# Second attention of a fused two-block kernel: the order in which a step turns probability tiles and computes scores

**Trace summary.** One profiled execution on the slowest core, in us unless ns is written; L12 is line 12 of the kernel. 1 busy time (PEld: TensorE's weight loads), 2 busy tenths in 40 slices (PEclk: granted clock), 3 DMA queues, 4 the chain that ended last, 5 costly groups with the idle time before them and its releaser, 6 DMA issues.

```text
span 1799.0 us, 21769 instructions
## 1 busy us (share of the span) xinstructions
PE 1667.3 (93%) x7712; PEld 1345.7 (75%) x7712; DVE 1130.0 (63%) x1754; ACT 725.8 (40%) x1211; POOL 153.4 (9%) x162
## 2 busy tenths in 40 slices
PE   7989889998999999999989978889899799999996
PEld 5867666666888888888867767777677588888885
DVE  6465588886666666752686577778855644344355
ACT  5234676655443232321443345543233443233232
POOL 0001310000120000000005940000000000000000
PEclk9989899999999999998999999999999899999998
DMA  4326841111545555531212210013222132323332
GB/s 152 94 83 187 166 96 47 53 55 47 185 142 170 194 197 192 176 129 53 86 55 82 83 36 1 1 47 93 72 81 94 60 103 94 94 93 95 99 98 94
DMA packets 46986, 179.01 MB, mean 100 GB/s; under 512 B 6257, under 2 KB 6513, under 8 KB 44609
## 3 DMA queue, kind: packets, MB, share of 16 engines
q1 hardware_dynamic: 38304, 136.75, 23.7%
q0 software_dynamic: 8608, 41.29, 7.9%
HBM read 168.04 MB, written 4.73 MB: 96 GB/s over the span
## 4 chain that ended last, share of the span: by engine, by line
PE 62%; DVE 18%; issue 5%; ACT 4%; DVEq 1%; DMA 0%; ACTq 0%; SPq 0%
PE ps L1772 17%; PE ps L1773 17%; PE ps L1774 17%; DVE conv L1656 3%; DVE neg_max L1612 1%; PE ps L1975 1%; PE ps L1977 1%; PE ps L1976 1%; PE ps L1936 1%; DVE pt_lo L1619 1%; DVE w_lo L1087 1%; PE ps L1961 1%; PE ps L2029 1%; PE ps L1916 1%; ACT w_hi L586 1%
## 5 line engine op out<-in xcount | busy, mean ns | idle before, releaser
L1772 PE MATMUL ps<-h_hi,w_hi 128*128 128x512 f32 x1216 | 487.1, 401 | 44.3 <-DVE w_lo L1110 13.1
L1773 PE MATMUL ps<-h_lo,w_hi 128*128 128x512 f32 x1216 | 478.5, 393 | 0.0
L1774 PE MATMUL ps<-h_hi,w_lo 128*128 128x512 f32 x1216 | 478.1, 393 | 0.0
L1772 PEld LDWEIGHTS ps<-h_hi,w_hi 128*128 128x128 f32 x1216 | 231.3, 190 | 107.6 <-issue 14.0
L1774 PEld LDWEIGHTS ps<-h_hi,w_lo 128*128 128x128 f32 x1216 | 231.2, 190 | 49.1
L1773 PEld LDWEIGHTS ps<-h_lo,w_hi 128*128 128x128 f32 x1216 | 231.4, 190 | 48.8 <-issue 2.4
L1087 DVE TENSOR_TENSOR w_lo<-raw,w_hi 128x1024 fp32r<-128x1024 f32 x151 | 194.1, 1288 | 96.1 <-ACT w_hi L586 77.4
L540 ACT ACTIVATE w_hi<-raw 128x1024 fp32r<-128x1024 f32 x147 | 154.4, 1052 | 169.8 <-DMA raw<-in_panels 169.7
L1772 PE MATMUL ps<-f_hi,w_hi 128*128 128x512 f32 x432 | 174.3, 403 | 0.0
L1773 PE MATMUL ps<-f_lo,w_hi 128*128 128x512 f32 x432 | 173.1, 401 | 0.0
L1774 PE MATMUL ps<-f_hi,w_lo 128*128 128x512 f32 x432 | 172.7, 400 | 0.0
(11 more groups left out here) (385 smaller groups left out, 2578.2 us busy)
## 6 DMA issues: line engine op xcount, KB each, us to landing
raw<-in_panels SPq DMA_DIRECT2D x252, 512.0 KB, 3.5
wm<-in_w_mod POOLq DMA_DIRECT2D x16, 1536.0 KB, 7.8
scratch_r<-r POOLq DMA_DIRECT2D x8, 320.0 KB, 9.2
X<-in_x SPq DMA_DIRECT2D x4, 512.0 KB, 7.7
bias<-scratch_c POOLq DMA_DIRECT2D x8, 256.0 KB, 9.0
kd<-k_hi POOLq DMA_DIRECT2D x16, 128.0 KB, 3.6
kd<-k_lo POOLq DMA_DIRECT2D x16, 128.0 KB, 5.2
bias<-scratch_r POOLq DMA_DIRECT2D x8, 256.0 KB, 3.0
```

The lines of the kernel that those rows point to most:

```text
L1772: pe.matmul(out, w_hi[:, u, b, :], hi[:, k, :N], start=start, stop=False)
L1773: pe.matmul(out, w_hi[:, u, b, :], lo[:, k, :N], start=False, stop=False)
L1774: ins = pe.matmul(out, w_lo[:, u, b, :], hi[:, k, :N], start=False, stop=stop)
```

**Starting point.**

- median of 3 runs: 1801.72 us
- the profiled execution's own time: 1800.77 us
- its span: 1799.0 us
- TensorE matmul busy: 1667.3 us (93%)
- VectorE busy: 1130.0 us (63%)
- ScalarE busy: 725.8 us (40%)
- chain that ended last: PE 62%, DVE 18%, issue 5%, ACT 4%
- granted TensorE clock, mean: 0.974

**Reference program.**

```python
def block_attention(q, k, v):
    ...
    def one_block(qblk):
        s = jnp.einsum('bqkgd,bskd->bkgqs', qblk, k, preferred_element_type=jnp.float32) * scale
        p = jax.nn.softmax(s, axis=-1)
        return jnp.einsum('bkgqs,bskd->bqkgd', p.astype(v.dtype), v)
```

**Modification.** The number of instructions and all waits stay as they are; the order within a step changes on three engines. On TensorE the order was scores 0, turn 0, scores 1, turn 1, value product 0, turn 2, value products 1 and 2; it becomes turn 0, turn 1, scores 0, value product 0, turn 2, scores 1, value products 1 and 2. On ScalarE the copies of turns 0 and 1 come before the first exponential and that of turn 2 between the two. On VectorE the low halves of turns 0 and 1 come before the first maximum and that of turn 2 between the two maxima; the scaling still follows all of them.

```diff
@@ ScalarE @@
         for w in range(UNITS + 2):
             hi_turn2(w - 1, 0)
+            hi_turn2(w - 1, 1)
             exp2(w, 0)
-            hi_turn2(w - 1, 1)
+            hi_turn2(w - 1, 2)
             exp2(w, 1)
-            hi_turn2(w - 1, 2)
             if w >= 2 and w % 2:
                 o2_hi(w // 2 - 1)
@@ VectorE @@
         for w in range(UNITS + 2):
+            lo_turn2(w - 1, 0)
+            lo_turn2(w - 1, 1)
             row_max2(w, 0)
-            lo_turn2(w - 1, 0)
+            lo_turn2(w - 1, 2)
             row_max2(w, 1)
-            lo_turn2(w - 1, 1)
-            lo_turn2(w - 1, 2)
             normalize2(w)
             if w >= 2 and w % 2:
                 o2_lo(w // 2 - 1)
@@ TensorE @@
         for w in range(UNITS + 1):
+            turn_p2(w - 1, 0)
+            turn_p2(w - 1, 1)
             qk2(w, 0)
-            turn_p2(w - 1, 0)
-            qk2(w, 1)
-            turn_p2(w - 1, 1)
             pv2(w - 1, 0)
             turn_p2(w - 1, 2)
+            qk2(w, 1)
             pv2(w - 1, 1)
             pv2(w - 1, 2)
```

**Estimate beforehand.** No engine alone was taken as the bound, but a chain of waits; the new order makes each step one string of about 9.8 us, so 15 x (9.8 - 7.24) = 38 us more: 1840 us, range 1832 to 1853.

**After the run.** Slower: a run takes 2.6% more time than it did.

The changed kernel took 1848.35 us (median of 4 runs, 1846.99 to 1849.28). That is 1.0257 times the kernel before, 95% interval 1.0243 to 1.0271: slower by about 46.6 us.

What follows compares the result with a forecast made beforehand.

Steps and rivals of the forecast that it cites:

- The string: Second attention, 15 steps: everything from one scaling to the next runs in one row, 9.68 us, raised to about 9.8.
- two starts of an idle ScalarE: Before both exponentials ScalarE is now idle; its start costs perhaps 0.08 us more each time.
- scaling to first low half: Each step, from the scaling's start to the first low half: 2.53 us.
- two low halves: Each step, the low halves of turns 0 and 1 on VectorE: 1.29 us, about 1.25 with overlap.
- first maximum to third low half: Each step, first maximum, its exponential, then copy of turn 2 up to the third low half: 2.77 us.
- that low half: Each step, the third low half itself on VectorE: about 0.65 us.
- second maximum to exponential: Each step, from the second maximum to its exponential: 1.17 us.
- exponential to scaling: End of each step, from the exponential to the scaling: 1.31 us.
- TensorE has slack inside the string: Between one scaling and the next, TensorE has time to spare except for turn 0.
- The clock: TensorE busy about two thirds of a step, some 3 us idle at its end; decides the upper side.
- a fall in all steps: TensorE's clock falls to half; first scores and turns add some 2 us a step, near 1872 us; one in ten.
- The way to a gain: Early turns feed value products in time, TensorE's waits of some 1.2 us a step vanish: 1784 us; faster 0.03.

**Why the prediction was right, and where it missed.**

**The main cause.** In the new order one unit's scaling, turns, copies and low halves stand ahead of the next unit's maxima and exponentials on every engine, and the scaling stands last. So each step becomes one string over three engines in which almost nothing overlaps: 9.67 us from scaling to scaling instead of 7.24. 15 x (9.67 - 7.24) = 36.5 us of the 46 us come from that; another 9.0 us come from TensorE's clock, which fell in nine of the 15 steps. The experiments show it from two sides. With the turns freed from their wait for the scaling the shortest steps fell from 9.67 to 8.14 us and the kernel took 1817.7 us; with the copy of turn 2 ahead of the first exponential they fell to 8.46 us; with both they were 6.99 us and the kernel took 1804.9 us, against 1801.3 us for the kernel before on the same chip (ratio 1.0014, 95% interval 1.0004 to 1.0024). In both kernels with free turns the turned data is not the probabilities, so they measure the ties and are no versions to use.

**The string, term by term.** The prediction summed 9.68 us from durations of the trace before and raised that to 9.8 for two starts of an idle ScalarE. A step at the full clock measured: scaling to first low half 2.53 (forecast 2.53), two low halves 1.21 (1.25), first maximum to third low half 2.84 (2.77), that low half 0.60 (0.65), second maximum to exponential 1.18 (1.17), exponential to scaling 1.32 (1.31), in all 9.68 us. Of the two additions for ScalarE one showed, with 0.07 us, and the overlaps gave it back. This step was right, and durations from the old order could be used for the new one because at the full clock no operation became longer, only their order changed.

**TensorE has slack inside the string.** That holds only at the full clock. There the first maximum follows the low halves with no wait. At half the clock it waited 0.60 us for the scores, and the eight transposes ahead of it took 1.97 instead of 1.09 us.

**The clock: the term that was mis-sized.** The prediction took the likeliest case to be a full clock, because a stretch before the change with TensorE busy 4.48 of 8 us had kept it, and gave a fall in all steps, 2 us each, one chance in ten (15 x 2 = 30 us on top of 1840, so 1870 us rather than the 1872 given). It came in between: six of 15 steps ran at 11.0 to 11.1 us with a granted clock of 0.69, 1.4 us more each, three at 9.8 to 9.9 us with 0.83, and six at 9.67 or 9.68 us with 1.00. Together they cost 154.07 - 15 x 9.67 = 9.0 us more than the string. That is about the distance between the forecast 1840 and the measured 1848.35 us: the clock was a term of 9 us that the central figure had at nothing. The range reached to 1853 us, so it held the result, but the sum behind 1840 us did not have this term. With TensorE's wait filled by products that nobody reads, the steps ran at the full clock, 9.67 us each but for the first, and the kernel took 1837.4 us. Of those 11 us 7.6 lie in the steps (154.07 - 146.51) and 1.5 us behind the last scaling, where the clock was low in the changed kernel when the gate products began (0.57 in one window of 4 us; 1.00 in the filled kernel). The Trainium skill, page "TensorE: Matmul & The Clock Gate", section "HAM oscillation — how this bites in real kernels", describes such a loop: each pass has a wait, the clock is throttled in it, and the next pass begins at half rate, so the cost is paid every pass. This trace agrees in kind, with a wait of 2.6 us a step, but here the clock fell in nine passes of 15, and six of them paid 1.4 us each.

**Rivals.** The way to a gain was that early turns let TensorE run on without its waits of 1.2 us a step (by its busy time in the trace before, 92.88 of 108 us, they were 1.0 us). The opposite came: its wait for the scaling alone is 2.6 us a step, since the scaling comes last in the step. That TensorE's order by itself is to blame is refuted by a kernel in which it was left as before: 1860.2 us. With TensorE's order alone the kernel took 1907.1 us, so the three orders fit each other better than either part fits the old rest; they are just all worse than the old one, which puts the scores and maximum of the first tile ahead of the first turned part and its low half, and the second maximum ahead of the other two low halves. How much of the 1907.1 us is the clock's is open, as no step of that run had a granted clock above 0.76.

**What stays open.** Why the clock fell in one step and not in the next, with waits of equal length, no run here shows. With the turns free and the copy ahead the shortest steps were shorter than the usual step before the change, 6.99 against 7.26 us, but three of 8.6 to 8.8 us, with a clock of 0.80 or 0.81, and 0.6 us for each finished head took that back; whether an order with such steps exists that still turns the probabilities wasn't tried.

**What to carry to other kernels.**

In a software pipeline over several engines, look for the operation that ends a unit's first half (here the scaling) and ask what stands between it and its next run: if every engine does the old unit's dependent work before it starts the new unit's, the step can become the plain sum of one unit's latencies. Here that sum, from durations of the old trace, met the step at the full clock to 0.1 us; where TensorE's own products at a low clock were in the string, as with TensorE's order alone, the same way of adding gave 11.2 us and 13.7 to 15.2 were measured. Keep work of the new unit that is ready (scores, maximum) ahead of work that waits for the end of the old one. When a change opens a wait on TensorE in every step, price the clock as a term of its own, in part of the steps; and when a repair shortens the string, expect the clock to take some of it back.

**What was not expected of the hardware.**

- The clock didn't follow the amount of waiting. With only VectorE's and ScalarE's orders changed TensorE waited twice a step, 1.6 and 2.5 us, about 4 us of 10.6, and over the steps the mean granted clock was 0.92. The changed kernel with one long wait of 2.6 us in 9.7 to 11.1 us (and one of 0.8 us in some steps) had 0.83, and the one with the copy of turn 2 ahead of the first exponential, with one of 2.5 us in mostly 8.5 to 9.9 us, had 0.85. With TensorE's order alone it waited two or three times a step, 1.9, 1.9 and mostly 0.7 us of some 14 us, and had 0.69, the lowest of all. So neither the longest single wait nor the sum of the waits puts these four runs in the order of their clocks.
- The low clock can come late: in one step it fell 1.2 to 1.4 us after TensorE had begun to work again (1121.77, against 1123.0 to 1123.2 us), in the middle of the first scores, and lengthened a step whose turns had run at the full clock to 9.87 us.
- 240 added products made the kernel 10.9 us faster than without them (1848.35 to 1837.41 us).
